# Per-tile RMSNorm and row prefetch at chunk boundaries of a two-layer hybrid decoder trunk

## The edit

The norm of a layer pass goes tile by tile: square, logarithm, exponential, multiply, eight transposes into one PSUM bank and one eviction of 128x1024, then the next row tile. In `finish_sc` the last norm goes tile by tile too, its output alternates between two buffers that the scan uses elsewhere (`ybuf`, `ytmp`), and behind each tile's store the same tile of the next chunk is loaded; the load of the whole chunk in `build` goes.

```diff
--- before.py
+++ after.py
@@ -252,7 +252,6 @@
         self.st1 = self.st12[:, 0:T]
         self.st2 = self.st12[:, T:2 * T]
         self.xsD = self.st12
-        self.xo = [sb("xo%d" % i, [128, D_MODEL], F32) for i in range(1)]
         self.ps = nc.alloc_psum_tensor("ps", [128, 8, 512], F32).ap()
         self.psb = self.ps.bitcast(BF16)
         self.ident_f = self.cm[:, 0:128]
@@ -393,19 +392,17 @@
         else:
             self.cp(self.Sbf, self.Sst[l], eng="act")
 
+        abank = (0, 2, 6, 4)
+        nw8 = V(pv[:, 0:1], [[1, 8], [0, 128]])
         for j in range(NCH):
+            cs = slice(j * 128, (j + 1) * 128)
             self.act(self.junk, xt[:, j, :], AF.Square, accum=ss[:, j:j + 1])
-        self.act(ss[:, 4:8], ss[:, 0:4], AF.Ln, scale=1.0 / D_MODEL, bias=EPS)
-        self.act(ss[:, 4:8], ss[:, 4:8], AF.Exp, scale=-0.5)
-        for j in range(NCH):
+            self.act(ss[:, 4 + j:5 + j], ss[:, j:j + 1], AF.Ln, scale=1.0 / D_MODEL, bias=EPS)
+            self.act(ss[:, 4 + j:5 + j], ss[:, 4 + j:5 + j], AF.Exp, scale=-0.5)
             self.tsmul(h[:, j, :], xt[:, j, :], ss[:, 4 + j:5 + j])
-        for kc in range(8):
-            for j in range(NCH):
-                self.tr(psb[:, kc, j * 128:(j + 1) * 128], h[:, j, kc * 128:(kc + 1) * 128])
-            nwb = V(pv[:, kc:kc + 1], [[0, T]])
-            self.tt(hT[:, kc, :], psb[:, kc, 0:T], nwb, ALU.mult,
-                    eng="dve")
-
+            for kc in range(8):
+                self.tr(psb[:, abank[j], kc * 128:(kc + 1) * 128], h[:, j, kc * 128:(kc + 1) * 128])
+            self.tt(hT[:, :, cs], V(psb[:, abank[j], 0:1], [[128, 8], [1, 128]]), nw8, ALU.mult)
         if STOP == "A":
             return
         bank_rot = [0]
@@ -787,28 +784,26 @@
 
     def finish_sc(self, sc):
         xt, ss = self.xt, self.ss
+        xos = [self.ybuf, self.ytmp]
         for j in range(NCH):
             rows = self.y_d[sc * T + j * 128: sc * T + (j + 1) * 128, :]
             if self.final_norm:
                 self.act(self.junk, xt[:, j, :], AF.Square, accum=ss[:, j:j + 1])
-        if self.final_norm:
-            self.act(ss[:, 4:8], ss[:, 0:4], AF.Ln, scale=1.0 / D_MODEL, bias=EPS)
-            self.act(ss[:, 4:8], ss[:, 4:8], AF.Exp, scale=-0.5)
-        for j in range(NCH):
-            rows = self.y_d[sc * T + j * 128: sc * T + (j + 1) * 128, :]
-            if self.final_norm:
-                xo = self.xo[0]
+                self.act(ss[:, 4 + j:5 + j], ss[:, j:j + 1], AF.Ln, scale=1.0 / D_MODEL, bias=EPS)
+                self.act(ss[:, 4 + j:5 + j], ss[:, 4 + j:5 + j], AF.Exp, scale=-0.5)
+                xo = xos[j % 2]
                 self.stt(xo, xt[:, j, :], ss[:, 4 + j:5 + j], self.fnw, ALU.mult, ALU.mult)
                 self.dma(rows, xo, q="pool")
             else:
                 self.dma(rows, xt[:, j, :], q="pool")
+            if sc + 1 < self.n_sc:
+                nrows = self.x_d[(sc + 1) * T + j * 128:(sc + 1) * T + (j + 1) * 128, :]
+                self.dma(xt[:, j, :], nrows, q="pool")
 
     def build(self):
         self.prologue()
         for sc in range(self.n_sc):
             xv = self.x_d[sc * T:(sc + 1) * T, :].rearrange("(j p) d -> p j d", p=128)
-            if sc > 0:
-                self.dma(self.xt, xv, q="pool")
             for l in self.layers:
                 self.layer_pass(sc, l)
             self.finish_sc(sc)
```

## What the kernel has to compute

```python
def rmsnorm(x, w):
    xf = x.astype(jnp.float32)
    y = xf * lax.rsqrt(jnp.mean(xf * xf, axis=-1, keepdims=True) + EPS)
    return (y * w.astype(jnp.float32)).astype(x.dtype)

def reference(x, ...):                       # x: (16, 2048, 1024) f32
    for i in range(DEPTH):                   # DEPTH = 2
        h = rmsnorm(x, norm_w[i])
        x = x + hybrid_mixer(h, w_in[i], ..., w_out[i])
    return rmsnorm(x, final_norm_w)
```

## Where the time went without the edit

| | |
|---|---|
| median of the timed runs | 4936.68 us (4933.95 to 4939.41) |
| the profiled execution | 4931.97 us; span of its slowest core 4930.9 us, of the fastest 4894.3 us |
| busy: PE, PEld, DVE, ACT, POOL | 66%, 29%, 34%, 33%, 18% |
| chain that ended last: PE, DVE, ACT, issue, DMA | 47%, 20%, 11%, 8%, 6% |
| PE idle before the transposes of `hy` | 547.8 us in 16 passes, ended by DVE |
| PE idle before the transposes of `yssd` | 482.9 us, 64 chunks of the scan |
| granted clock of TensorE, mean | 0.83 |

### One profiled run, no edit

The page is one execution under the profiler, slowest core; times in us unless marked ns, Lnnn a source line. Parts: engine busy times, 40 slices in busy tenths (PEclk is TensorE's granted clock), DMA queues, the critical chain, the costliest instruction groups (busy, mean ns, idle before and its releaser), DMA issues.

```text
span 4930.9 us, 48057 instructions; the slowest of 8 cores (4894.3 to 4930.9 us)
## 1 busy us (share of the span) xinstructions
PE 3236.2 (66%) x16025; PEld 1436.9 (29%) x16328; DVE 1690.7 (34%) x2507; ACT 1650.3 (33%) x2617; POOL 903.4 (18%) x465
## 2 busy tenths in 40 slices
PE   0141777568775786577776686677775777756866
PEld 0010333223332332233332233233332333322322
DVE  0002334343342434333333434323343343324343
ACT  0111333343333434243333433333343333334332
POOL 0012112030311203021120303022120302103030
PEclk9975888888887888788888888788887888878887
DMA  9879221212223121222213121321212122231212
GB/s 122 124 137 111 78 111 69 103 43 103 77 98 116 69 103 52 94 77 94 86 69 118 44 95 69 115 98 69 104 68 84 71 103 77 81 124 52 81 56 77
DMA packets 60336, 434.06 MB, mean 88 GB/s; under 512 B 7296, under 2 KB 7296, under 8 KB 15744
## 3 DMA queue, kind: packets, MB, share of 16 engines
q1 hardware_dynamic: 49776, 355.46, 19.7%
q0 software_dynamic: 10320, 75.50, 9.6%
HBM read 458.20 MB, written 60.82 MB: 105 GB/s over the span
## 4 chain that ended last, share of the span: by engine, by line
PE 47%; DVE 20%; ACT 11%; issue 8%; another core or an unknown queue 6%; DMA 6%; POOL 2%; DVEq 0%; ACTq 0%; POOLq 0%; SPq 0%
PE ps L272 44%; PE ps L277 3%; ACT junk L292 3%; DVE LT L296 3%; DVE hy L296 2%; DVE xdd L296 2%; ACT L292 2%; DMA ring<-wbf 2%; DVE ybuf L296 2%; DVE cv L296 2%; POOL X L296 1%; ACT LT L292 1%; DVE S L296 1%; DMA y<-xo 1%
## 5 line engine op out<-in xcount | busy, mean ns | idle before, releaser
L272 PE MATMUL ps<-hT,ring 128*128 128x512 bf16 x3600 | 971.3, 418 | 39.7 <-ACT gz L292 24.1
L296 POOL TENSOR_TENSOR X<-ahl,ugo 128x1024 bf16<-128x1024 bf16 x256 | 584.9, 2313 | 1825.0 <-DVE ahl L317 1806.8
L272 PE MATMUL ps<-ring,hy 128*128 128x512 bf16 x2016 | 516.6, 418 | 92.3 <-DVE hy L296 86.9
L272 PEld LDWEIGHTS ps<-hT,ring 128*128 128x128 bf16 x3712 | 388.8, 107 | 543.7 <-issue 207.2
L272 PE MATMUL ps<-ring,hT 128*128 128x512 bf16 (+1 forms) x2012 | 416.8, 363 | 40.6 <-DMA ring<-wbf 34.2
L272 PE MATMUL ps<-cin,ring 128*128 128x512 bf16 x1922 | 431.2, 379 | 3.6
L292 ACT ACT_TABLE_LOAD x241 | 309.2, 1283 | 364.6 <-DMA bv<-bvec 180.8
L277 PE MATMUL ps<-identb,hy 128*128 128x128 bf16 x512 | 64.7, 306 | 547.8 <-DVE hy L300 547.8
L277 PE MATMUL ps<-identb,yssd 128*128 128x128 bf16 x512 | 60.8, 282 | 482.9 <-DVE yssd L300 482.7
L296 POOL TENSOR_TENSOR st<-xs_tm,bv 128x1024 f32<-128x1024 bf16 x64 | 163.7, 2559 | 1145.9 <-ACT B_tm L315 838.3
L272 PEld LDWEIGHTS ps<-ring,hy 128*128 128x128 bf16 x2048 | 215.5, 106 | 386.2 <-issue 199.0
(11 more groups left out here) (103 smaller groups left out, 3645.3 us busy)
## 6 DMA issues: line engine op xcount, KB each, us to landing
ring<-wbf SPq DMA_DIRECT2D x336, 1024.0 KB, 6.0
wbf<-wpack POOLq DMA_DIRECT2D x42, 1024.0 KB, 57.0
y<-xo POOLq DMA_DIRECT2D x32, 512.0 KB, 2.9
xt<-x POOLq DMA_DIRECT2D x7, 2048.0 KB, 9.1
xt<-x SPq DMA_DIRECT2D x1, 2048.0 KB, 58.2
fnwb<-fnw SPq DMA_DIRECT2D x1, 512.0 KB, 120.4
cm<-cmat SPq DMA_DIRECT2D x1, 384.0 KB, 88.1
bv<-bvec SPq DMA_DIRECT2D x2, 32.0 KB, 169.2
```

The costliest lines, as they stand in the source:

```text
L272: self.S.add("pe", lambda e: e.matmul(out, lhsT=lhsT, rhs=rhs, start=start, stop=stop), reads=[lhsT, rhs], writes=[out])
L296: self.S.add(eng, lambda e: e.tensor_tensor(out=out, in0=in0, in1=in1, op=op), reads=[in0, in1], writes=[out])
```

## On the chip

New time over old: 0.9811, so faster.

| | before | after |
|---|---|---|
| median before; ratio of the change | 4937.65 us | ratio 0.9811, interval 0.9798 to 0.9823: about 4844 us |
| profiled execution, span of its slowest core | 4931.97, 4930.9 us | 4856.02, 4855.0 us |
| PE, DVE, ACT busy | 66%, 34%, 33% | 68%, 35%, 35% |
| DMA on the chain | 6% | 4% |
| PE idle before the transposes of `hy` | 547.8 us | 433.5 us |

The change is 1.9% faster. Six of the changed kernel's eleven executions (5016 to 5083 us) ran at a lower granted clock of TensorE on half of the cores or on all, as executions of every kernel here sometimes do, and the ratios leave such executions out.

The account below looks back on a forecast made before the run. It took the heads of layer passes as the bound, where TensorE stands still and DVE, ACT and DMA form the chain. 4937 - 115 (chunk heads) - 10 (last stores) + 35 (second-layer heads) = 4847; forecast 4846 us, 4808 to 4882.

Parts of the forecast that it names:

- The gain at the chunk boundary: Seven chunk heads: alternating output buffers and row tiles loaded early gain 15 to 18 us each, about 115 in all.
- one rate: Chunk head's stores and loads: 4 MB take about 18 us if they share the same transfer rate, less if they don't.
- The loss by the per-tile norm: Eight second-layer heads: in-order DVE takes about 3.25 us a tile; second block ends about 4.4 us later, 35 us lost.
- The other half of that reason: Pass heads: no projection matmul can start before the fourth tile, on a mostly idled TensorE, 0.43 us a matmul at first.
- The end of the program: Behind the last chunk: its stores gain about 10 us.
- The way to slower: One queue's loads and stores delay each other and weights; prefetch gains nothing, 16 passes lose 4.4 us: 4997 us; chance 0.03.
- the two terms that were off: Chunk heads' gain of about 115 us over seven, and second-layer heads' loss of 35 us over eight.

## Afterwards

### Why the prediction was right

**The main cause.** Before the change, between row chunks, TensorE waited while the last norm ran in one batch, four stores went out one after another through a single buffer, and the 2 MB load of the next chunk followed behind them. With the change the last norm goes tile by tile, stores alternate between two buffers and each row tile is loaded as soon as it has been read. From the last residual add to the second projection block a chunk boundary took 46.2 us before and 30.4 after: 15.8 us, seven times, 111 us. With these changes alone, and the norm of the layer pass as before, the kernel took 4821.81 us, ratio 0.9741 (0.9677 to 0.9804), and the chunk boundary 31.2 us: the gain is there.

**The gain at the chunk boundary: right.** The prediction put the last tile's landing 14 to 20 us after the last add and the second block at 28 to 31, a gain of about 115 us in all. The trace has 17.8 and 30.4, and 111 us. It reckoned that 4 MB through one queue take about 18 us if they share one rate, from 2.9 us for 512 KB (the median of the 32 stores; the profile row that it names has 3.02) and 9.2 us for 2 MB, and less if they don't; from the first issue to the last landing the trace has 16. That one rate set these 16 us is not shown: the third and fourth stores, and the loads behind them, went out only when an earlier store had freed its buffer (the multiplies stand 5.6 and 10.3 us after the last add). The Trainium skill, "SBUF — State Buffer", section "The DMA setup-cost knee", gives about 2 us plus the bytes at 436 GB/s; by it 2 MB would be an estimated 6.8 us, where the traces have 9.2, and 512 KB 3.2, where they have 2.9. The measured pair was the one to use.

**What the prediction did not separate: three parts.** Time after the last residual add, in us, as means over the seven boundaries of the traced core; the norm of the layer pass is as before in all four kernels:

| kernel | first multiply of the last norm | last rows landed | second block |
|---|---|---|---|
| before | 3.4 | 30.1 | 46.2 |
| last norm by tile, two buffers, no prefetch | -0.1 | 19.9 | 36.0 |
| last norm by tile, prefetch, one buffer | -0.1 | 23.7 | 36.2 |
| last norm by tile, two buffers, prefetch | -0.1 | 18.5 | 31.2 |

The tile-by-tile last norm is worth about 3.4 us: no run has it alone at a boundary, but with a single buffer and nothing left to prefetch the end of the program gained just that, 23.1 to 19.7 us. Beyond it the second buffer gains 6.8 us and the prefetch by itself 6.6, and both together 11.6, so the two overlap by about 2 us and otherwise add. The prefetch gains 3.7 us by letting the first three tiles' squares run while the fourth is on its way, with either buffering, and the rest by landing the rows earlier: 3 us with one buffer, 1.4 with two. The prediction's sum holds the first part without naming it, since it lets the transfers start 2 us after the last add, where before the first store went out 5.2 us after it.

**The loss by the per-tile norm: right in kind, mis-sized.** The prediction said that DVE, in order, must wait for the transposes of a tile before it may start the next tile's multiply, 3.25 us a tile, that no projection matmul can start before the fourth tile, and that this would cost the eight second-layer heads 4.4 us each, 35 us. The trace has 3.22 us a tile and 3.3 us a head, 26 us. The term was too high because the first tile's transposes ran faster than assumed (0.61 us instead of 1.03) and the sixteen matmuls after them took 5.3 us to the second block, not the 5.6 that its numbers imply. With the per-tile norm alone the kernel took 4994.16 us, ratio 1.0100 (1.0066 to 1.0133). Of the 3.3 us a head only 0.9 lie ahead of the moment when `hT`, the transposed norm that the projection reads, is complete (12.3 us after the last add instead of 11.4); the other 2.4 lie behind it. DVE's order alone is enough to undo the loss: with only the next tile's multiply moved ahead of the eviction, the second-layer head fell from 17.6 to 13.6 us, below the 14.25 of before, and the kernel to 4797.17 us, ratio 0.9716 (0.9651 to 0.9782). The Trainium skill, "PSUM — Partial Sum Buffer", section "Engine vs sequencer instructions", says that the queues of ScalarE, VectorE and GpSimdE are strict FIFO. This trace agrees: DVE stood idle 1.33 us before three of the four evictions, with the next multiply behind it.

**The other half of that reason: true, and the larger part of the loss.** Each projection block contracts all of `hT` over 512 columns, so with evictions by tile nothing can start before the fourth tile. With the batched norm each eviction completes one of the eight slices that the first block contracts, and its first matmul starts 2.2 us before `hT` is complete; with the per-tile norm it starts 0.15 us after. That is nearly all of the 2.4 us. With the next multiply moved ahead of the eviction `hT` was complete 7.8 us after the last add, 3.6 us sooner than in the kernel before, but the second block came only 0.7 us sooner: 5.8 us passed between `hT` and the second block, against 2.8 before. Of these 3.0 us about 2.4 are the lost overlap and the rest slower matmuls (5.6 us for the sixteen instead of 5.0, at a granted clock of 0.65 instead of 0.74).

**The end of the program: right.** The last four stores were to gain about 10 us; the stretch from the last add to the end went from 23.1 to 11.4. About 3.4 us of it are the last norm, and 8.3 the second buffer.

**The way to slower did not come.** Loads and stores did delay one another (at one boundary the four 512 KB stores took 3.7, 7.2, 5.2 and 3.3 us instead of 2.9, and a 512 KB load 6.0 at the median), but the landing of the last tile at 18 us left most of the gain. The sum, 4847 us, and the forecast, 4846, stand beside about 4844 measured. That they agree to 3 us is partly luck: the two terms that were off, 4 us too much gain and 9 us too much loss, partly cancel.

### What to carry to other kernels

When stores wait for one another through one buffer and a load waits behind them, follow the chain and price each part by the waits that it takes out; here an earlier start (the last norm tile by tile), a second buffer and an early load were worth 3.4, 6.8 and 6.6 us, and the last two overlapped by 2. Before two runs are read as the two halves of a change, ask what both contain: here both held the earlier start. A loop turned from stage by stage to tile by tile puts the last stage of one tile ahead of the first stage of the next on the same engine: skew it by one tile, or the pipeline runs in turn (3.22 us a tile here). And ask what the consumer needs first: a matmul that contracts over everything gains nothing from three early tiles out of four, while a slice of the contraction lets it start early (2.2 us here).

### What the runs showed of the hardware

What TensorE did just ahead of the projection went with the clock at which the projection ran. In the changed kernel the transposes come in four bursts of eight, 2.2 us apart; with the batched norm 29 of the 32 run in one piece of 3.25 us. The windows over the transposes and stores, the first matmuls and what follows, in a chunk head of the changed kernel (stretch, us, PE busy, PEld, DVE, ACT, POOL, granted clock, DMA share, GB/s):

```profile
3163.00:3189.00 26.00, 4.67 (x35) 3.24 (x34) 13.54 (x15) 9.78 (x25) 4.35 (x8) 0.55 0.58 202
3189.00:3194.00 5.00, 5.00 (x15) 1.90 (x14) 0.24 (x2) 0.59 (x1) 0.00 (x0) 0.59 0.00 0
3194.00:3224.00 30.00, 29.98 (x142) 13.44 (x140) 2.96 (x21) 15.89 (x24) 0.00 (x0) 1.00 0.12 39
```

A clock of 0.5 is the level of 1.2 GHz, 1.0 that of 2.4. The first sixteen matmuls took 5.78 us where eight alone take 1.89 once the clock is full. The kernel before, with PE alone, in a chunk head (transposes, then first matmuls) and in a second-layer head:

```profile
3219.60:3225.70 6.10, 3.98 (x32) 0.50 0.00 0
3225.70:3230.10 4.40, 4.05 (x18) 0.89 0.00 0
4638.00:4644.30 6.30, 4.05 (x32) 0.50 0.02 8
4644.30:4648.90 4.60, 4.56 (x16) 0.75 0.00 0
```

And the first matmuls in the second-layer heads of the changed kernel and of the one with the skewed order:

```profile
4583.00:4588.00 5.00, 5.00 (x17) 0.72 0.00 0
4523.00:4528.50 5.50, 5.45 (x17) 0.64 0.00 0
```

So at the chunk heads the batched norm hands the projection a TensorE that comes up sooner (0.89 against 0.59); in the second-layer heads the changed kernel is hardly behind (0.72 against 0.75), and the skewed one is (0.64). No run changed the bursts alone, so that they are the cause is argued, not shown.
